# B11+B22 of w_down formed by a copy transfer and an adding transfer instead of by GpSimd

### What does this kernel compute?

```python
x = layer_norm(ALPHA * x + mix, ln1_g[l], ln1_b[l])      # mix: the attention groups, unchanged here
hdn = jnp.square(jax.nn.relu(jnp.einsum('bsd,df->bsf', x, w_up[l])))   # d = 2048, f = 8192
ff = jnp.einsum('bsf,fd->bsd', hdn, w_down[l])
x = layer_norm(ALPHA * x + ff, ln2_g[l], ln2_b[l])
```

### Which lines change?

The four GpSimd sums of a column pair that write `misc` are taken out. SyncE copies B11 into `misc` with a plain transfer, at its place in the order of work just ahead of m2, when B11 has landed and `misc` is free. GpSimd then issues an adding transfer of B22 onto `misc`, ahead of the two adding transfers that it issued already. The slot of B11 may be loaded again only when that sum has landed.

```diff
-          "bsum_p": ("b_both", "b_diff2")}
+          "bsum_p": ("b_diff2",)}
...
                         h.wait_ge(*at("b_row1", p, s, j))
+                        h.wait_ge(*at("b_both", p, s, j))
...
             def bsums(p, s, j):
                 b11, b12, b21, b22 = [btile(p, s, j, i, k) for i in range(2) for k in range(2)]
-                h.wait_ge(*ring_at(("wdn", p, s, j, 0)))
                 h.wait_ge(*ring_at(("wdn", p, s, j + 2, 1)))
-                if j:
-                    h.wait_ge(*at("ps", "m1", p, s, 0, 3))
-                else:
-                    h.wait_ge(*at("hid", p, s, 7, 0))
-                    h.wait_ge(*at("hid21", p, s))
-                done(add(b_misc, b11, b22, ALU.add), "b_both", p, s, j)
+                h.wait_ge(*at("b_copy", p, s, j))
+                landed(h.dma_start(out=b_misc, in_=b22, accum_op=ALU.add, max_dma_last_dim=4096), "b_both", p, s, j)
...
+            def bcopy(p, s, j):                       # SyncE
+                h.wait_ge(*ring_at(("wdn", p, s, j, 0)))
+                if j:
+                    h.wait_ge(*at("ps", "m1", p, s, 0, 3))
+                else:
+                    h.wait_ge(*at("hid", p, s, 7, 0))
+                    h.wait_ge(*at("hid21", p, s))
+                landed(h.dma_start(out=b_misc, in_=btile(p, s, j, 0, 0)), "b_copy", p, s, j)
...
-            own = {"vband": vband, ..., "phase": reload}
+            own = {"vband": vband, ..., "bdiff1": bcopy, "phase": reload}
```

More of the change, by code:

```diff
@@ L1703, in sync_program @@
             landed(h.dma_start(out=pat_f[:], in_=scanpat), "scanpat")
-            own = {"vband": vband, "kproj": kproj, "chunk": chunk, "residual": residual, "affine": affine, "rsave": rsave, "phase": reload}
+            own = {"vband": vband, "kproj": kproj, "chunk": chunk, "residual": residual, "affine": affine, "rsave": rsave, "bdiff1": bcopy, "phase": reload}
             for p in range(2):
```

### What does the profiler show before the change?

How to read it: one execution, slowest core, us unless ns; L and a number is a source line. 1 busy time by engine, 2 the same in 40 slices (tenths; PEclk the granted TensorE clock), 3 DMA queues, 4 the chain that set the end, 5 groups by cost and what they waited for, 6 DMA issues and landing times.

```text
span 2688.7 us, 39171 instructions; the slowest of 8 cores (2646.4 to 2688.7 us)
## 1 busy us (share of the span) xinstructions
PE 2568.1 (96%) x13552; PEld 1269.0 (47%) x13552; DVE 1676.4 (62%) x2135; ACT 828.6 (31%) x1633; POOL 388.6 (14%) x348
## 2 busy tenths in 40 slices
PE   6999999999999999999998999899999999999988
PEld 3445674444444444444443677344444444444433
DVE  3643544676856866856457444566776676676648
ACT  3334645332204204204203554423402502501500
POOL 2100000000330330330100000000051051051000
PEclk9999999999999999999999999999999999999999
DMA  9773446636486486486668555753677467467452
GB/s 148 120 126 67 81 79 141 153 64 126 86 170 106 82 174 105 82 174 105 134 119 177 79 84 97 151 130 63 123 126 149 86 123 151 87 121 149 91 126 110
DMA packets 92430, 313.34 MB, mean 117 GB/s; under 512 B 34768, under 2 KB 53840, under 8 KB 60880
## 3 DMA queue, kind: packets, MB, share of 16 engines
q0 software_dynamic: 52992, 236.50, 52.5%
q1 hardware_dynamic: 39248, 74.34, 8.9%
HBM read 467.08 MB, written 23.07 MB: 182 GB/s over the span
## 4 chain that ended last, share of the span: by engine, by line
PE 82%; DVE 6%; DMA 5%; issue 3%; ACT 2%; POOL 1%; DVEq 0%; ACTq 0%; POOLq 0%; SPq 0%
PE psum L427 27%; PE psum L675 26%; PE psum L740 16%; PE psum L769 7%; DVE racc L1053 2%; PE psum L492 2%; DMA wring<-w_down 2%; DMA xreg<-w_down 1%; ACT racc L800 1%; DVE racc L1056 1%; DMA y<-racc 1%; POOL spare L1534 1%; DMA wring<-wring 1%; DVE rext L1053 1%; DMA rexu<-w_gate 1%
## 5 line engine op out<-in xcount | busy, mean ns | idle before, releaser
L1053 DVE TENSOR_TENSOR racc<-racc,psum 128x1024 f32<-128x1024 f32 (+1 forms) x368 | 375.5, 1053 | 258.2 <-PE psum L740 110.0
L427 PE MATMUL psum<-xreg,wring 128*128 128x512 bf16 x1792 | 404.0, 383 | 15.3 <-ACT racc L800 11.1
L427 PE MATMUL psum<-wring,xreg 128*128 128x256 bf16 (+1 forms) x2592 | 350.4, 294 | 1.9 <-DVE rexu L1056 1.9
L427 PEld LDWEIGHTS psum<-wring,xreg 128*128 128x128 bf16 x2592 | 250.4, 98 | 93.3 <-issue 15.1
L427 PEld LDWEIGHTS psum<-xreg,wring 128*128 128x128 bf16 x1792 | 174.5, 99 | 224.1 <-issue 30.1
L1004 ACT COPY misc<-psum 128x512 f32<-128x512 f32 x58 | 34.0, 586 | 640.9 <-PE psum L675 633.8
L675 PE MATMUL psum<-xreg,spare 128*128 128x512 bf16 x928 | 219.2, 379 | 0.0
L740 PE MATMUL psum<-spare,xreg 128*128 128x512 bf16 x768 | 183.9, 401 | 28.2 <-DVE racc L1053 19.1
L675 PE MATMUL psum<-xreg,wring 128*128 128x512 bf16 x928 | 209.8, 379 | 0.0
L1053 DVE TENSOR_TENSOR spare<-wring 128x1024 bf16<-128x1024 bf16 (+1 forms) x186 | 162.4, 877 | 67.7 <-DMA wring<-w_down 54.7
L740 PE MATMUL psum<-wring,xreg 128*128 128x512 bf16 x768 | 169.7, 379 | 2.9 <-DVE xreg L1053 2.9
(11 more groups left out here) (153 smaller groups left out, 3267.1 us busy)
## 6 DMA issues: line engine op xcount, KB each, us to landing
wring<-w_up POOLq DMA_DIRECT2D x64, 1024.0 KB, 13.5
wring<-w_down POOLq DMA_DIRECT2D x60, 1024.0 KB, 10.2
wring<-w_gla POOLq DMA_DIRECT2D x26, 1024.0 KB, 10.4
wring<-wring POOLq DMA_DIRECT2D x24, 1024.0 KB, 8.7
racc<-x_own SPq DMA_DIRECT2D x16, 1024.0 KB, 15.0
y<-racc SPq DMA_DIRECT2D x15, 1024.0 KB, 4.0
rext<-r_saved SPq DMA_DIRECT2D x12, 1024.0 KB, 8.2
xreg<-xT_prev POOLq DMA_DIRECT2D x16, 512.0 KB, 22.3
```

The costliest lines, as they stand in the source:

```text
L427: ins = h.matmul(out, lhsT=lhs(kc), rhs=rhs(kc), start=kc == 0, stop=kc == 15)
L1053: return h.tensor_tensor(out, in0, in1, op)
```

### How fast was the old version?

| what | value |
|---|---|
| three timed runs | 2678.66, 3070.03, 3088.08 us |
| profiled execution | 2690.19 us; span 2688.7 us on core 5, the slowest |
| spans of the eight cores | 2646.4 to 2688.7 us, granted clock 0.985 to 0.993 |
| PE busy | 2568.1 us (96%) |
| DVE busy | 1676.4 us (62%) |
| POOL busy | 388.6 us (14%) |
| L1534 POOL misc<-wring (B11+B22) | x48, 119.9 us |
| L1534 POOL spare<-wring (B21-B11) | x48, 112.8 us |
| share of PE in the chain that ended last | 82% |

### What was expected?

TensorE was taken to set the end, with DMA the limit in second pairs; 4 us for each of six second pairs, 24 us, on about 2680 us was written as 2701 us, 8 times in 10 between 2672 and 2738 us.

### Faster or slower?

Change in run time: +0.34%.

The changed kernel is slower by a third of a per cent: the ratio to the kernel before is 1.0034, 95% interval [1.0022, 1.0046], some 9 us of 2,680. The forecast of 2701 us, 21 us more than the 2680 us that it started from, had the direction and more than twice the size. (The ratios leave out executions in which one die ran long at a lower clock; this is why three timed runs of before span 2,679 to 3,088 us.)

The account below looks back on a forecast made before the run.

Parts of the forecast that it names:

- 3 us for the copy: Second column pairs: the copy of B11, inside the full DMA stretch, pushes B12 and with it m3 back some 3 us.
- VectorE's relief: VectorE without GpSimd's sum beside it: a little speed might return, under 1 us for a pair.
- the adding transfer's 1 us: Second pairs: it queues behind the last load, ahead of B12+B11 needed by m6; most of 8.7 us fits, 1 us allowed.
- TensorE sets the end: Whole span: TensorE is busy in 96%, GpSimd's sums not in its way; removing one frees about 8 us off the path.
- First pairs give or lose about 1 us each: First column pairs, with a less loaded DMA queue: give back or lose about 1 us each.
- The sum: Second pairs: 4 us for each of six, 24 us; from about 2680 us the forecast gives 2701 us, 0.8% slower.
- The strongest way to come out not slower: Copy slips between packets without delaying B12; VectorE closes its backlog earlier, shortening the stop before m3: about 2672 us.

### Why the direction was right and the size wrong

The main cause of the slowdown is the copy of B11, which adds work to DMA engines that are already full (busy share 1.00 to 1.04) while the second column pair's blocks are loaded; the block that VectorE waits for, B12, lands later, and with it everything up to m3. With the copy made and nothing else (no adding transfer, no sum) the kernel took 1.0058 [1.0042, 1.0074] of the time before; with the adding transfer alone 0.9997 [0.9979, 1.0016]; with no sum at all 1.0011 [0.9978, 1.0044]. In the traces the second pair's m3 starts 54.46 us after the first pair's with the copy alone, 52.43 us with the adding transfer alone and 52.36 us with neither. That the copies of second pairs do this, and not those of first pairs, rests on the change in second pairs alone, which cost as much (1.0037 [1.0019, 1.0054]) as the whole change (1.0034); the copy in second pairs by itself was not tried.

The forecast added up 3 us for the copy and 1 us for the adding transfer in each of six second pairs. Two of its terms failed: VectorE's relief, which it put at nothing, and the adding transfer's 1 us, which did not show. Point by point:

- *TensorE sets the end, and taking GpSimd's sum away returns under 1 us a pair, which does not enter the sum.* TensorE's part is right, and the relief is as small as that. Leaving it out is the first step that failed. GpSimd's sum ran beside VectorE's B12-B22, which feeds m3: 3.58 us before, 2.29 us after, so it was stretching an instruction on the very chain that the copy lengthened. With the sum left out and nothing in its place, the mean of the eight cores' spans fell by 3.7 us (standard error 1.5), with the adding transfer alone by 6.1 us (1.4): some 4 to 6 us that the forecast did not count. The time of the slowest core does not resolve this.
- *The copy pushes B12 and m3 back by some 3 us, 18 us in all.* This was right, in mechanism and in price. The start of m3 moved by 2.0 us (54.46 against 52.43 us with the adding transfer alone). After the longer stop m3 itself is slower, 9.23 us in the mean against 8.45 us (in one pair with the copy alone it took 9.77 us at a mean granted clock of 0.72, between the two levels of 1.2 and 2.4 GHz, and m1 behind it 7.07 us at 1.00), and the two pairs of a step take 2.7 us longer (104.97 against 102.23 us). By the mean of the eight spans over all executions it is 3.4 us a step. That 3 us came out of landing times was luck: the forecast took 4.0 us, of a store from another stretch, and the copy took 12.0 us to land.
- *The adding transfer queues behind the last load and delays m6, 1 us a step, 6 us in all.* This is the second step that failed. The transfer is issued only when the copy has landed, and its sum is read by m1, ahead of m6: on core 7 TensorE waited 17.8 us for it, in nine stops. Yet no time was lost by it that the runs resolve: both pairs take 105.02 us in the changed kernel and 104.97 us with the copy alone, and with both transfers made and m1 not waiting for them the kernel gained nothing (1.0072 [1.0039, 1.0104]). The traces suggest why. What the first pair loses at m1 comes off the wait for B12 (from m3 to the next m2 37.01 us after the change and 34.59 us with the copy alone, yet m3 of the second pair comes 54.47 and 54.46 us after that of the first). In second pairs m1 stops for 0.79 us in the mean, but the stop before m3 is shorter and m3 takes 8.28 us instead of 9.23 us. No run tests this exchange by itself.
- *First pairs give or lose about 1 us each, nothing on balance.* With the change in first pairs alone the mean of the eight spans rose by 6.1 us (standard error 1.8), 1 us a pair; the slowest core does not resolve it (1.0013 [0.9978, 1.0049]), and its cause stays open.
- *The sum.* Six times 4 us on 2680 us make 2704 us; the forecast wrote 2701 us, and none of its terms gives the 3 us between. Measured by the mean of the eight spans, the copy costs some 18 to 20 us and the relief gives back 4 to 6 us, 14.2 us in all with the copy alone. The time of the slowest core rose by 9 us (6 to 12 by the interval). Why the two measures differ is not shown. In the traces of before and after a step lost 1.13 us (1.60 us later B12, less 1.29 us faster B12-B22, plus 0.81 us behind m3), 6.8 us in all, with a standard error of some 0.65 us a step.
- *The strongest way to come out not slower* was a copy that does not delay B12, and a VectorE that closes its backlog earlier without GpSimd's sum. Only the second half happened: B12-B22 was done 1.29 us faster, and B12 came 1.60 us later.

### What carries over to other kernels?

Do not price an added transfer by the time from issue to landing. The copy took 12.0 us to land and 2.4 us of the sixteen DMA engines, and it moved the start that hung on the delayed load by 2.0 us; the step lost 2.7 us, because the engine that stood longer also ran slower behind the stop. Ask what the transfer runs beside. The copy was issued on another queue, 5.8 us behind the load that ended the wait, and still delayed it; the adding transfer, on the loads' own queue, cost nothing that the runs resolve, though it took more of the engines (4.1 us each from before to after). Whether the queue or the later moment spared that load was not tested.

Before calling work on a second engine free, look for instructions on the critical chain that run beside it and are longer there than elsewhere. A stop of TensorE ahead of a wait for a load that it does not delay can be given back at that wait: with the sum left out m2 came 1.94 us earlier and B12-B22 only 0.47 us.

A difference of 1 or 2 us a step between two traces of different occasions can come from the occasion. Here the traced execution of before was 8.8 us longer, in the mean of its cores, than the executions timed later beside the experiments, and the traces put the relief at 2.1 us a step where those executions give 0.6 us.

### What did the runs show of the hardware?

VectorE's and GpSimd's sums of two SBUF operands do not run side by side. In the kernel before, a first pair in the timeline of core 5, and all of GpSimd's sums into `misc` (duration ns min/median/max):

```profile
701.28 10.93 POOL L1534 TENSOR_TENSOR misc<-wring 128x1024 bf16<-128x1024 bf16 x4 [2.94 <-DVE xreg L1056]
701.84 4.21 DVE L1053 TENSOR_TENSOR spare<-wring 128x4096 bf16<-128x4096 bf16 x1
...
L1534 POOL TENSOR_TENSOR misc<-wring x48: 2107/2118/4182, 701.3 to 2413.1; 128x1024 bf16<-128x1024 bf16 x48
```

and the same VectorE instruction on core 5 after, with no GpSimd sum beside it:

```profile
705.15 2.28 DVE L1053 TENSOR_TENSOR spare<-wring 128x4096 bf16<-128x4096 bf16 x1
```

VectorE's 4.21 us is its 2.28 us and most of one GpSimd instruction of 2.118 us; GpSimd's longest, 4182 ns, is its median and some 2.06 us of VectorE's. Each looks as if it waited for the other's instruction to end. The Trainium skill says this on the page "SBUF — State Buffer" ("Who interferes with whom", and its summary of rules): a VectorE instruction with two SBUF inputs contends with a GpSimd instruction that reads SBUF, and the one that starts second is blocked until the first is done. The trace agrees, with the numbers above.

The other surprise is how little the landing time says: with the DMA engines full the copy took 12.0 us to land and, by the mean of the eight cores, 2.4 us of the sixteen engines.
